# Packed constants behind x, a row spread by TensorE, and half-width inverse levels in a hybrid decoder layer

### What is the reference?

```python
h = rmsnorm(x, norm_w);  proj = h @ w_in            # 4104 columns in all
# group A, per head of 128, chunks of 64 tokens
qkv = silu(causal_depthwise_conv(concat(gq, gk, gv), conv_w)); gq, gk = l2norm(gq), l2norm(gk)
m     = where(strict, (k_beta @ k.T) * decay, 0)
t_inv = solve(eye + m, eye)                          # lower triangular inverse
u, w  = t_inv @ v_beta, t_inv @ (k_beta * exp(g_cum))
# scan over chunks: v_new = u - w @ S;  o = q_dec @ S + a_qk @ v_new
#                   S = S * exp(g_last) + k_dec.T @ v_new
o_a = rmsnorm(o, gdn_norm_w) * silu(gz)
# group B, per head, q and k split 2 x 64, causal with ALiBi
p   = softmax(s1) - lam * softmax(s2)                # lam from the four lambda rows
o_b = rmsnorm(p @ v, diff_norm_w) * (1 - lam_init) * silu(dz)
out = rmsnorm(x + concat(o_a, o_b) @ w_out, final_norm_w)
```

### What was edited?

It does four things. The constants are packed on the host: what were eleven loads of the group `late` are now two, c_masks and c_rows, and they are issued behind the last tile of x; a_log and dt_bias come in the row of wba. norm_w comes as one row of 4 KB into one partition, and TensorE spreads it over 128 partitions with a matmul by ones. The products of levels 0 and 1 run on the 32 of 64 columns that the level changes, and at level 1 one of two halves of the first z2 product is left out; the masked copy handles half as many elements. All five queues have a new order.

```diff
-            for dst, src, landed_ in ((nwrow, norm_w.to_broadcast([P, D]), nw_in), (ident[:], c_ident, ident_in),
-                                      (wba, wba_d, wba_in), (cw[:], conv_d, cw_in)):
+            for dst, src, landed_ in ((nw1, norm_w, nw_in), (ident[:], c_ident, ident_in),
+                                      (wba_row, wba_d, wba_in), (cw[:], conv_d, cw_in)):
...
             sp.dma_start(xs[:, 0, :], x_d[0:P, :]).then_inc(x_in[0], 16)
+            sp.dma_start(wst[:], first_weight(0)).then_inc(w_land, 16)
             sp.dma_start(xs[:, 1, :], x_d[P:2 * P, :]).then_inc(x_in[1], 16)
-            sp.dma_start(wst[:], first_weight(0)).then_inc(w_land, 16)
...
-            const = [(alog, a_log.to_broadcast([P, H])), (dtb, dt_bias.to_broadcast([P, H])),
-                     (headc[:], c_head), (tri, c_tri)]
+            const = [(headc[:], c_head), (tri, c_tri)]
...
-            late = [(after[:], c_after), (upto[:], c_upto), (block_[:], c_block), (id16[:], c_id16),
-                    (level_f, c_level),
-                    (gnw[:], gdn_norm_w.to_broadcast([P, P])), (dnw[:], diff_norm_w.to_broadcast([P, P]))]
-            late += [(lrow[:, n, :], row.to_broadcast([P, 64]))
-                     for n, row in enumerate((lambda_q1, lambda_k1, lambda_q2, lambda_k2))]
+            late = [(masks[:], c_masks), (staged_rows, c_rows)]
...
-                    if i == NT - 4:
+                    if i == NT - 1:
                         for dst, src in late:
                             sp.dma_start(dst, src).then_inc(late_in, 16)
-                    if i == NT - 1:
                         for dst, src in ((keys[:], c_keys), (diag[:], c_diag)):
                             sp.dma_start(dst, src).then_inc(keys_in, 16)
...
+            pe.wait_ge(nw_in, 16)
+            pe.wait_ge(ones_set, 1)
+            for half in range(2):
+                pe.matmul(PJ[half][:], ones[0:1, :], nw1[:, half * BLK:(half + 1) * BLK], start=True, stop=True)\
+                    .then_inc(nw_mm, 1)
...
-            dve.wait_ge(nw_in, 16)
+            for half in range(2):
+                dve.wait_ge(nw_mm, half + 1)
+                dve.tensor_copy(nwrow[:, half * BLK:(half + 1) * BLK], PJ[half][:]).then_inc(nw_set, 1)
+            dve.wait_ge(nw_set, 2)
...
+        def blocks(of, b, odd):
+
+            return of.rearrange("p (q e n) -> p q e n", e=2, n=b)[:, :, odd, :]
...
                             for r in HALF:
-                                mm = pe.matmul(SQ[r, at], A[r, GC * g + c, r], TU[r, g % 2, 1, c, :], start=True,
-                                               stop=True)
+                                mm = pe.matmul(SQ[r, c * 32:(c + 1) * 32], A[r, GC * g + c, r],
+                                               blocks(TU[r, g % 2, 1, c, :], BB << v, 1), start=True, stop=True)
...
+                            for r in HALF[0:LEVELS - 1 - v]:
+                                pe.matmul(Z[r, c * 32:(c + 1) * 32], Ys[r, c, :], blocks(T_[r, c, :], BB << v, 0),
+                                          start=True, stop=True)
                             for r in HALF:
-                                pe.matmul(Z[r, c * 64:(c + 1) * 64], Ys[r, c, :], T_[r, c, :], start=True, stop=True)
-                            for r in HALF:
-                                mm = pe.matmul(Z[r, (GC + c) * 64:(GC + c + 1) * 64], T_[r, c, :], Ys[r, c, :],
-                                               start=True, stop=True)
+                                mm = pe.matmul(Z[r, (GC + c) * 32:(GC + c + 1) * 32], T_[r, c, :],
+                                               blocks(Ys[r, c, :], BB << v, 1), start=True, stop=True)
...
-                        dve.copy_predicated(TU[:, g % 2, :, :, :],
-                                            level[:, v, :, :][:, :, None, :].to_broadcast([P, 2, GC, 64]),
-                                            ZB[0][:].rearrange("p (s c n) -> p s c n", s=2, c=GC)).then_inc(tu, 1)
+                        b = BB << v
+                        dve.copy_predicated(changed(g % 2, b), level[:, v, :, :].rearrange("p s (q n) -> p s q n", n=b),
+                                            ZB[0][:, 0:2 * GC * 32].rearrange("p (s q n) -> p s q n", s=2, n=b))\
+                            .then_inc(tu, 1)
```

More of the change, by code:

```diff
@@ new lines @@
+        kq*5 conv*12 kq*4 z0*2 gram sc z0*2 tv conv*2 sc conv*2 sc conv*2 sc conv*2 gram z1*4 conv*2 y conv*3 z2
+        conv*2 y conv*2 z2 conv pt*2 conv y conv*3 tk conv pt conv pt conv*3 tv z2 conv y conv*2 s2 conv s3 conv*2
+        s1 z2 s2 gram s3 conv*4 s1 conv*2 s2 y conv s3 z2 conv*3 s1 y conv s2 tk tv s3 conv*4 s1 conv*2 gram conv pv
+        z2 oq conv sc s2 y conv s3 z2 s1 sc y conv sc z2 conv sc y conv s2 kq*2 s3 kq*2 s1 tk kq s2 kq z2 kq*4 s3
+        kq*7 gram s1 kq pt gq kq s2 kq s3 tv pt y kq s1 z2 kq*2 s2 kq*2 s3 kq pt s1 kq*2 s2 kq*2 s3 kq*2 s1 y kq s2
@@ new lines @@
+        kq z2 s3 kq y kq s1 z2 tk conv*6 gram conv*2 s2 pt tv s3 z1*2 pv y s1 z1 z2 s2 z1 y s3 conv*2 z2 s1 conv y
+        s2 conv s3 z2 sc s1 sc z0*3 s2 sc s3 z0 dv s1 tk dv s2 dv*3 s2 s3 tv sc s3 dv y dv*2 z2 conv*7 s1 y conv oq
+        s2 z2 conv*2 y conv*2 tk conv s3 pt conv s1 conv gram s2 conv pt conv s3 conv pt conv*6 dv*7 s1 pt dv s2
+        gram conv tv conv*2 s3 conv*5 dv*16 conv s1 z2 conv pv y s2 sc s3 conv sc conv s1 conv sc s2 conv*2 sc s3
+        conv z2 kq*3 s1 kq conv*2 s2 conv*6 y pt conv*3 z2 conv*2 y conv*3 tk z1*4 conv gram conv*7 kq*5 z2 s3 gq pt
@@ new lines @@
+        s1 pt kq s2 kq*2 tv pt y s3 kq z2 s1 kq*2 s2 kq s3 y pv z2 s1 kq*3 s2 kq s3 kq*3 s1 y kq*2 z2 s2 tk kq s3
+        kq*2 s1 kq*2 s2 gram tv s3 kq*6 y conv*4 s1 z0*2 s2 sc s3 z0*2 z2 s1 sc*2 s2 y conv s3 z2 conv s1 conv s2
+        conv y s3 conv s1 tk conv s2 conv tv z2 conv s3 sc s2 y conv s3 conv z2 s1 conv oq gq y conv s2 conv*2 s3 z2
+        conv s1 conv*3 pt y s2 pt conv z2 conv s3 pt conv*4 tk s1 gram s2 conv pt conv s3 conv*2 tv s1 y conv s2
+        conv s3 z2 conv gram s1 conv*5 s2 y conv s3 z2 conv*2 s1 y conv s2 tk conv s3 z2 conv*3 s1 conv*2 s2 conv s3
@@ new lines @@
+        conv*3 s1 conv*4 s2 conv*2 s3 dv*2 s1 dv*4 y dv*9 gram z2 dv*15 s2 y dv*2 z2 conv s3 y conv*2 z2 s1 tk conv
+        s2 pv s3 gram sc s1 conv*4 sc s2 sc s3 z1*3 s1 y z1 sc s2 z2 kq s3 kq y s1 kq*3 s2 kq*4 s3 z2 kq s1 y kq s2
+        kq*2 s3 pt tk s1 z2 kq*2 s2 kq s2 s3 pt*2 kq*3 pt s3 y kq s1 kq*2 s2 pv s3 kq sc s1 z2 sc s2 y tv s3 z2 tv
+        s1 kq*2 s2 y kq s3 z2 kq s1 y kq tv kq s2 z2 sc kq*2 y kq z2 tk kq y kq s3 kq tk s1 z2 kq s2 dv*3 sc s3 dv*4
+        s1 dv*2 s2 dv*2 s3 dv*10 s1 pt*2 s2 dv*2 pt*2 y s3 dv*2 s1 z2 dv*2 s2 dv*3 s3 y dv*2 s1 conv*2 s2 conv*2 s3
@@ L200 @@
-        dv y prg wo dv pt*2 s2 pt*2 conv s2 convb pv y s2 tk ot y s2 z0 ot s2 full y ex*2 ot tk prg*3 s2 prg ot oq
-        s2 pt*4 s2 pv s1 s2 s3 s1 s2 s3 ot*2
+        xq w xq xb xq w xq xb*2 w xq w xb xq*3 conv xq convb xq xb dv xb xq xb xq conv xb*2 xq xb xq convb kq xq xb
+        xq xb*2 conv xb*2 convb xb gate*2 dv gate*4 dv gbm*2 dv gbm e2 gbm conv convb conv convb conv*2 w kq tv w kq
+        tv convb kq w convb conv w conv convb kq convb w z0 tv w conv ex*2 z1 w prg y prg*3 convb y conv w pt*2 full
@@ new lines @@
+        y convb tk pt conv pt tv y convb s2 conv gbm s2 convb s2 y conv full y s2 tk tv conv convb gbm pv oq convb
+        s2 y*2 full y conv s2 w ex*2 kq s2 tk prg*4 kq gbm pt s2 kq tv y pt convb s2 e2 pt kq s2 y s2 full y kq tk
+        gbm conv s2 pt w tv y convb pv s2 w y z1 full y s2 conv w s1 s2 z0 s3 s1 tk w s2 convb gbm s2 s3 tv y ex*2 w
+        prg*4 dv y conv oq s2 full w y tk convb pt gbm s2 conv pt*2 convb conv convb pt dv s2 tv conv convb dv*2 w
+        pv y s2*2 conv ex*2 convb s2 prg*4 kq conv y pt convb full y conv w tk gbm z1 conv w pt*2 s2 w kq tv y pt e2
@@ new lines @@
+        s2 w convb y pv full convb s2 kq y s2 tk kq gbm s2 tv w y kq conv s2 w z0 s2 y w full s2 s1 y s3 s1 tk s2
+        convb tv conv s2 gbm y ex*2 convb y s2 prg*3 oq prg s3 conv full e2 pt y pt s2 convb pt gbm conv tk s2 pt tv
+        y s2 convb conv s2 y convb full y conv s2 tk convb s2 conv convb s2 conv convb gbm y dv*3 s2 y w dv full y
+        tk s2 gbm pv w conv s2 y z1 s2 ex w kq y ex s2 prg*4 w s2 s1 full y kq pt tk s1 s3 s2 w pt*2 s3 s2 pt y kq
+        s2 pv s2 y tv full tv s2 y convb y kq tv s2 y tk full y tk kq s2 ex*2 s2 dv prg*4 wo*2 dv pt*2 s2 wo pt*2 y
@@ new lines @@
+        tap*4 convb tap*4 convb w_low*2 kq gram w_low grama w_low tap*3 kq tap*4 convb tap kq w_low*2 convb tap*3
+        w_low*2 tap*3 convb kq tap*2 gram w_low*2 sc z0 grama convb sc*3 w_low*2 gram tap grama tap pr z1 tap w_low
+        tap w_low z2 prg convb prg*2 tap prg tap z2 tap w_low tap pt*2 convb w_low pt tap pt tap*2 z2 tap convb s3
+        tap s1 tap z2 tap gram s3 tap grama s1 convb s3 z2 s1 s3 tap*4 s1 tap*2 convb tap gram grama pv z2 tap sc
```

(110 more changed lines are left out.)

85 lines of the change are left out of this document (15 added, 70 removed).

### Where does the old version spend its time?

The page is one execution under the profiler, slowest core; times in us unless marked ns, Lnnn a source line. Parts: engine busy times, 40 slices in busy tenths (PEclk is TensorE's granted clock), DMA queues, the critical chain, the costliest instruction groups (busy, mean ns, idle before and its releaser), DMA issues.

```text
span 715.7 us, 18007 instructions; the slowest of 8 cores (703.2 to 715.7 us)
## 1 busy us (share of the span) xinstructions
PE 669.2 (94%) x6997; PEld 476.1 (67%) x6997; DVE 466.9 (65%) x1137; ACT 333.2 (47%) x775; POOL 219.5 (31%) x473
## 2 busy tenths in 40 slices
PE   2997899999799999999999999899999989999984
PEld 2956854665566568857857677476696667798551
DVE  3896536898567745895476938488626925578744
ACT  4865243437354525654236543474214823473621
POOL 1322031665417302820440114726302432002011
PEclk9998899999999999999999999999999999999996
DMA  8744021242211201430022203120103211341001
GB/s 263 219 128 155 3 69 35 88 117 64 46 33 37 69 30 37 112 89 18 19 49 75 76 21 98 18 68 25 32 2 96 80 42 42 94 131 56 6 30 59
DMA packets 46082, 48.86 MB, mean 68 GB/s; under 512 B 29040, under 2 KB 33840, under 8 KB 45872
## 3 DMA queue, kind: packets, MB, share of 16 engines
q1 hardware_dynamic: 45424, 47.08, 22.9%
q10 hardware_dynamic: 576, 0.65, 0.4%
HBM read 40.60 MB, written 7.11 MB: 67 GB/s over the span
## 4 chain that ended last, share of the span: by engine, by line
PE 72%; POOL 7%; DVE 6%; issue 3%; DMA 3%; ACT 1%; SPq 1%; POOLq 0%; DVEq 0%; ACTq 0%
PE bank L805 41%; PE bank L1076 3%; PE bank L1045 3%; POOL T L1783 3%; POOL prod L1780 3%; PE bank L1020 3%; PE bank L966 2%; PE bank L946 2%; PE bank L978 2%; PE bank L994 2%; PE bank L1003 2%; PE bank L968 2%; PE bank L911 2%; PE bank L900 2%; PE bank L1032 2%
## 5 line engine op out<-in xcount | busy, mean ns | idle before, releaser
L805 PE MATMUL bank<-xTh,W 128*128 128x512 f16 (+3 forms) x944 | 280.8, 359 | 0.1
L805 PE MATMUL bank<-xTl,W 128*128 128x512 f16 (+3 forms) x472 | 168.1, 358 | 0.0
L805 PEld LDWEIGHTS bank<-xTh,W 128*128 128x128 f16 x944 | 92.9, 100 | 80.6 <-issue 6.1
L805 PE MATMUL bank<-W,xTh 128*128 128x128 f16 x1280 | 114.6, 221 | 0.0
L805 PE MATMUL bank<-W,xTl 128*128 128x128 f16 x640 | 111.5, 221 | 0.0
L805 PEld LDWEIGHTS bank<-W,xTh 128*128 128x128 f16 x1280 | 100.5, 99 | 3.8 <-issue 1.7
L805 PEld LDWEIGHTS bank<-xTl,W 128*128 128x128 f16 x472 | 47.1, 100 | 29.4 <-issue 0.3
L805 PEld LDWEIGHTS bank<-W,xTl 128*128 128x128 f16 x640 | 63.3, 99 | 0.0
L1802 POOL TENSOR_TENSOR TU<-TC,block 128x256 f32<-128x256 f32 x32 | 24.0, 771 | 106.2 <-PE bank L994 106.0
L1342 DVE SCALAR_TENSOR_TENSOR W<-wst,W 128x512 f16<-128x512 f32 x60 | 41.4, 718 | 18.2 <-ACT W L1083 18.1
L1755 POOL TENSOR_TENSOR A<-A,after 128x512 f32<-128x512 f32 x16 | 21.6, 1353 | 89.2 <-DMA A<-g_scr 87.9
(11 more groups left out here) (219 smaller groups left out, 1336.0 us busy)
## 6 DMA issues: line engine op xcount, KB each, us to landing
wst<-in_w SPq DMA_DIRECT2D x30, 512.0 KB, 3.6
SC<-in_x SPq DMA_DIRECT2D x16, 512.0 KB, 7.0
A<-g_scr SPq DMA_DIRECT2D x16, 256.0 KB, 3.4
a_scr<-A SPq DMA_DIRECT2D x16, 256.0 KB, 2.0
wst<-in_w_out SPq DMA_DIRECT2D x4, 512.0 KB, 3.5
Cv<-in_w_out SPq DMA_DIRECT2D x4, 512.0 KB, 4.2
keys<-in_c_keys SPq DMA_DIRECT2D x1, 1024.0 KB, 9.6
A<-a_scr SPq DMA_DIRECT2D x64, 8.0 KB
```

The lines of the kernel that those rows point to most:

```text
L805: mm = pe.matmul(dst, lhs, rhs, start=start, stop=stop)
```

### What were the times without the change?

| | |
|---|---|
| time, median of 3 runs | 714.83 us (712.82 to 716.32) |
| profiled execution | 717.76 us, span of its slowest core 715.7 us |
| TensorE matmuls busy | 669.2 us, 94% of the span |
| TensorE weight loads busy | 476.1 us, 67% |
| VectorE busy | 466.9 us, 65% |
| ScalarE busy | 333.2 us, 47% |
| GpSimd busy | 219.5 us, 31% |
| spans of the 8 cores | 703.2 to 715.7 us, granted clock 0.975 to 0.991 |

### Did it help?

The kernel now needs 2.3% less time.

The changed kernel takes 697.88 us (697.10 to 698.83), against 714.1 us before in the same runs: a ratio of 0.977, with a 95% interval of 0.9745 to 0.9795, or 16 us less. The profiled execution took 698.83 us, and its slowest core spans 696.8 us. The slowest core alone carries about 2 us of noise, so each experiment is also given by the median of its eight cores ("median core", and of that the median over the executions), and every median leaves out the executions in which one die ran slow.

The account below looks back on a forecast made before the run. TensorE, busy 94% of the span, was taken to bound the kernel; 11 us from the front plus 12 us from the inverse, less 3 us for stalls from new queue orders, gave 695 us, range 684 to 707.

Parts of the forecast that it names:

- the loads of x: Front of the kernel, to 80 us: earlier x tiles return idle time and low clock, about 11 us in all.
- the narrower inverse products: Inverse levels: halved moving columns and a quarter of level-two second-product matmuls left out return 12 us in the likeliest case.
- the new orders: State chain: changed queue order opens stalls costing 3 us; at worst TensorE waits, clock falls, whole gain lost, 719 us.
- the wide norm_w: Start of the kernel: 512 KB spread sharing queues with first x tiles becomes one 4 KB row, freeing about 2 us.
- x13: Late x tile, issued at 47.45 us behind eleven constant loads: would go 3 to 4 us earlier and land faster.
- The low clock: TensorE from 40 to 80 us: reduced clock costs 6.9 us, of which 4 to 5 us were expected back.
- full gain: Inverse products, about 54 us of TensorE's time: about 27 us returned if columns set the pace; under half counted.
- the skipped quarter: Inverse, second product at level two: a quarter of its matmuls left out, counted within the 27 us.

### Why the total was right and the sum behind it was not

The forecast was 695 us, from 714.83, by 11 us from the loads of x and 12 us from the narrower inverse products, less 3 us lost to the new orders. The kernel takes 697.9 us. That the total fits is luck: the inverse gave some 10 us less than forecast and the orders 9 to 16 us more.

**The main cause.** The gain is mostly idle time of TensorE: 46.5 us before, 29.9 us after on the slowest cores, while its busy time fell by 2.3 us. It comes from the new loads and the new queue orders together, and not from the narrower inverse. The last two columns are the idle time of TensorE in two stretches, as medians of the eight cores of the profiled execution ("median core" is the median of the eight cores' spans, and of that the median over the executions):

| | slowest core, us | median core, us | idle 0 to 80 us | idle 80 to 640 us |
|---|---|---|---|---|
| old loads, old orders | 714.2 | 707.5 | 19.7 | 11.2 |
| new loads, old orders | 707.7 | 701.9 | 11.7 | 9.0 |
| old loads, new orders | 708.4 | 702.9 | 25.4 | 2.9 |
| new loads, new orders | 694.8 | 690.7 | 10.4 | 3.9 |
| the same with the half-width inverse (the change) | 697.9 | 689.0 | 11.1 | 4.0 |

By the median core the loads alone give 5.6 us and the orders alone 4.6 us, but both together 16.8 us: 6.6 us exist only in the pair. They come from the first 80 us: with the old loads the new orders add 5.7 us of idle time there, with the new loads they take 1.3 us away, 7.0 us between the two. (From 80 to 640 us the two overlap by 3.1 us, so idle time accounts for some 4 of the 6.6 us; the rest is as small as the scatter of the medians.) It is seen as well in when the last transposition of x starts (median of the eight cores): 73.0 us before, 67.9 with the loads alone, 77.2 with the orders alone, 64.5 with both. The new orders run x through faster if its tiles are there, and stall on them if they are not. Behind the front the orders save by themselves, 8.2 us of idle time with the old loads and 5.1 us with the new, as the projections are laid where TensorE waited, on the slowest core, for ScalarE's copies in the recurrence (7.7 us in all, 4.5 the longest) and for GpSimd's blocks (4.1 us). TensorE's busy time, as a median of the cores, is some 4 us shorter with the new orders too (665.9 us before, 661.9 with the orders alone, 661.7 in the change); why is open.

**The loads of x, forecast at 11 us.** Right in direction, and between the two measured sizes: 6.5 us under the old orders, 13.6 us under the new (slowest core, 708.4 to 694.8). The step that said the wide norm_w costs the first tile 2 us held: loading it wide again moves the first transposition from 9.2 to 11.7 us (medians) and the kernel to 699.6 us, 1.7 us slower, which is near the noise. The step that said x13, the fourteenth tile of x, would go 3 to 4 us earlier and land faster held as well: it is issued at 43.2 us and not at 47.3, and lands 3.6 us after its issue and not 8.9 (medians of the eight cores), so that more of the 9 us by which it is there earlier comes from the transfer than from the issue. But the forecast spoke of moving the constants behind x and of packing them in one breath, and they are not worth the same. With the same bytes ahead of x13 as two loads the kernel takes 699.2 us, as eleven loads 704.3 us; moving the two behind x gives the last 1.3 us, to 697.9, within the noise. These eleven issues hold SyncE's queue for 6 us ahead of the tile (41.12 to 47.21 us with x13 behind them), and that costs more than the bytes. The old eleven loads cost more again: under the same orders, with the old loads, the kernel takes 708.4 us, and x13 10.0 us to land where it takes 5.1 behind the eleven new ones. Of those 4.1 us the wide norm_w is 1.7; the rest is not taken apart. Six of the old eleven spread one row over 128 partitions, which would fit the slow landing.

**The low clock, forecast to give back 4 to 5 us of the 11.** Next to nothing came back. In the two stretches that it priced at 6.9 us, 40 to 65 and 65 to 80 us, the clock of the slowest core is 0.97 and 0.66 after, which costs 5.9 us (25 x 0.03 + 15 x 0.34). By the median of the cores from 60 to 80 us the low clock cost 3.4 us before and 4.3 us after (each 20 us times one less the granted clock). From 65 to 80 us it was 0.66 after, though TensorE had been busy 24.46 of the 25 us ahead of that stretch. The forecast took the idle time ahead of it for its cause, and priced it from one core that was lower than most.

**The inverse on half the columns, forecast at 12 us.** This is the step that failed. It gave nothing that can be shown in the time: with full width put back in the changed kernel it takes 694.8 us against 697.9, and its median core 690.7 against 689.0 us. The first product takes 0.61 us from its start to the next projection at 64 columns and 0.59 us at 32, the second 1.08 and 1.05 or 1.04 us; over the 64 products that is an estimated 1.8 us (32 x 0.02 + 16 x 0.03 + 16 x 0.04). The forecast named the reason, that the 64x64 stationary loads are as many as before, and then counted nearly half of the full gain all the same. (Its full gain of 27 us is half of the products' 54 us and leaves out the skipped quarter, some 2 us more, which changes nothing here.) The two halves of the array run side by side: sixteen passes on both halves take 0.68 us with their tail, and eight passes of the same size on one half take 0.68 us too. With a single pass of 0.22 us, each half takes a pass every 66 ns ((0.68 - 0.22) / 7) whatever its partner does, and every 63 ns ((0.66 - 0.22) / 7) with 32 columns. So the columns do not set the pace. That the stationary load does fits, and was not isolated. The Trainium skill, page "TensorE: Matmul & The Clock Gate", section "LDWEIGHTS (loading the stationary operand)", puts such a load at its number of columns divided by 1.2, in ns, from which 64 columns would be an estimated 53 ns. The trace's 63 to 66 ns lie somewhat above it, and by it halving the moving columns would change nothing; measured, it changed 3 ns of 66. The Trainium skill, page "TensorEngine Tiling (Array Packing)", section "Instruction Overhead", says that a matmul with one moving column has the latency of one with 60 and warns against taking the tiling factor from a dimension that is already small. The trace agrees in kind, with 0.03 us of 1.08 returned for half of 64 columns.

**The skipped quarter at level 1** was part of the same term. It leaves out passes of one half only, and the other half still has its sixteen: the product takes 1.04 us with 24 passes and 1.05 us with 32, both with 32 columns. A pass left out on one of two halves that run side by side is not time.

**The new orders, forecast as a loss of 3 us.** Wrong in sign. Alone they make the old kernel 5.7 us faster, and on top of the new loads 12.9 us (707.7 to 694.8). The forecast treated the order as a risk, since a static order cannot be priced from the diff. What could have been read ahead is that the idle time outside the front, 13 us between 80 and 655 us on the slowest core, was there to be had by order alone; the orders took some 8 us of it.

### What carries over to other kernels?

A queue that issues constants between the tiles of a stream delays the stream by the number of its issues, here at 0.43 us each and 6 us for eleven with the gaps and the longer ones among them, so pack them first and move them second. Look also at how long the next tile takes to land: behind eleven loads of which six spread one row over the partitions it took 8.9 us, and 3.6 us with nothing ahead of it. Before narrowing a small matmul, check by its rate on one half and on both whether its columns set the pace; if the columns do not, only fewer passes on the half that has most can be expected to save anything. Where all queues are reordered along with a change, run the order with the old code and the old order with the new code: here each gave some 6 of the 19 us that the two gave without the narrower inverse, and the rest came only with both.

### What did the runs show of the hardware that was not expected?

- Matmuls of 64x64 float32 blocks with 32 moving columns go hardly faster than with 64: passes lie 29 and 31 ns apart over both halves ((0.66 - 0.22) / 15 and (0.68 - 0.22) / 15), and 24 passes that are uneven over the halves take 1.04 us where 32 take 1.05.
- The clock fell to 0.66 of full from 65 to 80 us with TensorE busy 13.93 of 15 us there and 24.46 of 25 us ahead of it, and much the same in the three kernels whose slowest core was read from 60 to 80 us (0.68 before, 0.74 after, 0.76 with the orders alone), with medians of the eight cores of 0.83, 0.79 and 0.80: less idle time in front of it did not keep the clock up.
- An issue on SyncE's queue took 0.43 us for 426 KB (128 partitions x 832 float32) as for the 32 KB of one lambda row; single ones took up to 1.3 us.
- Behind eleven loads, six of them with one row spread over 128 partitions, the DMA engines were 8% busy for 6 us with a tile of 512 KB issued and waiting; it took 11.3 us to land, and 3.6 us without them.
- Masked copies on VectorE of 128x256 in place of 128x512 elements took 437 in place of 729 ns, 0.6 of the time for half the elements, with no effect that shows in the kernel's time.
